# Thirty tiles of a layer's input projection in 15 pairs by Strassen's method, and the gate sums taken to the merge stage

## The chip, the cores and the metric

One core of one Trainium2 chip runs one layer of a hybrid mLSTM and windowed-attention backbone for 640 tokens (512 latent, 128 context). The metric is the device time of one execution in microseconds, the median of several runs. Five engines work side by side, each on its own queue, in that queue's order: PE (TensorE) multiplies, DVE (VectorE) and ACT (ScalarE) do elementwise work, POOL (GpSimd) and SP (SyncE) issue most of the DMAs. They meet at semaphores.

## The reference, cut to what matters

```
u    = rmsnorm(x, norm_pre_w) * (1 + scale) + shift            # 640 x 2048
shift, scale, gate = split(silu(c) @ w_ada + b_ada, 3)         # w_ada 2048 x 6144
parts = split(u @ w_in)                                        # w_in 2048 x 11792
y_b  = windowed attention of parts * silu(az)
y_a  = bidirectional mLSTM of parts * gates
merged = sigmoid(ga) * (y_a @ w_proj_a) + sigmoid(gb) * (y_b @ w_proj_b)
out  = x + gate * rmsnorm(merged @ w_out, norm_post_w)
```

Everything is float32. `u @ w_in` is the largest product; the part that concerns us is 34 of its 93 tiles of 128 columns. The `gate` third of the modulation is 2 x 2048 numbers (one row for latent tokens, one for context tokens), a product of a 2-row matrix with 2048 x 2048 of `w_ada`, needed only by the output stage.

## The kernel before, in words

PE multiplies in a reduced float32 type, so each operand is split into a high part and a low rest. u lies in SBUF transposed as XH + XL (128 partitions x 16 blocks of 128 features x 640 tokens). A **tile** is 128 columns of `w_in`: it comes in two halves of 8 feature blocks each, 512 KB, into one of four slots of RAW. For each half ACT copies RAW to WH (high part, L645, "hi"), DVE writes RAW - WH to WL (L888, "lo"), and PE multiplies WH with XH and with XL and then WL with XH (L1445, L1454): 8 blocks x 3 products x 2 token halves = 48 matmuls of 320 columns. WH and WL have two slots each, so hi of one half waits until PE has done the half two before it. A tile ends in two PSUM banks; ACT copies them to OUTS (L655) and POOL stores them to DRAM (`proj`).

The program runs in stages, and every queue follows the same order of tiles, written out by hand: the start (modulation, u), the plain tiles T_L0 to T_L1 (indices 2 to 33, 32 tiles), 32 tiles with the attention between their matmuls (L1), 24 tiles with the mLSTM (L2), 16 **merge** tiles (columns of `w_proj_a` and `w_proj_b` against y), and the **out** stage (`w_out`).

Where the weights come from matters: SP has one queue. `w_half` (L369 to L373) waits until the slot of RAW has been split (semaphore lo_done) and then issues the load. In the plain tiles of the first loop (`l0_body`) SP also issues, behind the two halves of a tile, two loads of `w_ada` (`gada_half`, L393, 512 KB each, two slots of AR). Each is the matter of one **gate step** on DVE (L1027): four multiply-adds of 128 x 512 that add two row blocks of `w_ada`, weighted by silu(c), to a running sum GACC. 32 steps make the gate sums. A load waits until the step two before it is done (semaphore gada_used). GACC goes to DRAM at the end of the plain tiles and comes back as GS in the merge stage.

In the merge stage DVE, for tile t, runs in this order: lo of the first half of tile t+1; `merge` of tile t (four products of PSUM with the sigmoid gates, L1286, and their sum into Y, L1289), which waits for the end of tile t on PE; lo of the second half of tile t+1. ACT runs the sigmoid of tile t and hi of the two halves of tile t+1. PE starts merge tile t+2 only when merge t is done (two sets of four banks).

Of the kernel before, what the change touches and what calls it, by code (L numbers as in the profile page):

```python
# [7 lines left out]
F32 = mybir.dt.float32  # L8
# [5 lines left out]
P = 128  # L14
# [24 lines left out]
T_L0, T_LM, T_L1, T_L2, T_MERGE, T_OUT, T_END = 2, 18, 34, 66, 90, 106, 122  # L39
# [54 lines left out]

C_IDENT, C_TRIF, C_TRIB, C_SEL, C_PERM, C_BAND, C_COS, C_SIN, C_END = 0, 128, 256, 384, 392, 520, 2056, 2568, 3080
# [47 lines left out]
def hybrid_layer(nc, x_prompt, x_sample, cache_k, cache_v, state_C, state_n, state_m, c, c_ctx, w_ada, b_ada,  # L143
# [4 lines left out]
    gsum = nc.dram_tensor("gsum_dram", (P, 2 * D), F32, kind="Internal").ap()  # L148
# [6 lines left out]
    with ExitStack() as ctx:  # L155
# [11 lines left out]
        Y = sb("Y", [P, KT, TOK])  # L167
        RAW = sb("RAW", [P, 4, 1024])
# [21 lines left out]
        WORK = sb("WORK", [P, 11500])  # L190

# [18 lines left out]
        AR = work(2048, "p (s n) -> p s n", s=2)  # L210
        MR = work(512)
        SCN = work(TOK)

        cursor[0] = 11500 - 2 * D
        GACC = work(2 * D, "p (v n) -> p v n", v=2)
        SQ = GACC[:, 0, :]


        XTG = WORK[:, 0:4 * TOK].rearrange("p (k t) -> p k t", k=4)
        start_raw = [RAW[:, s, :] for s in range(4)] + [AR[:, s, :] for s in range(2)]  # L220
# [3 lines left out]
        start_wl = [WL[:, 0, :], WL[:, 1, :], wide_l[:, 0:1024], wide_l[:, 1024:2048]]  # L224

# [56 lines left out]
        NPW = WORK[:, xr_at + 2 * D:xr_at + 3 * D]  # L282
        SSQ = work(20, "p (b n) -> p b n", b=5)
# [16 lines left out]
        gada_used, gacc_init, gacc_stored = sem("gada_used"), sem("gacc_init"), sem("gacc_stored")  # L300
        gacc_zero, gs_in, ones_set = sem("gacc_zero"), sem("gs_in"), sem("ones_set")
        sq_done, ms_done, rstd_done, xn_done = sem("sq_done"), sem("ms_done"), sem("rstd_done"), sem("xn_done")
# [31 lines left out]
        gate_chain, dve_chain, pool_chain = sem("gate_chain"), sem("dve_chain"), sem("pool_chain")  # L334
# [5 lines left out]
        def _(sp):  # L340
# [46 lines left out]
            for t in range(T_L0):  # L387
                in_tile(t, 0, P * (t + 2))

            def gada_half(ch, q):  # L390
                if not (isinstance(ch, int) and q < 2):
                    sp.wait_ge(gada_used, 8 * ch + (q - 1))
                sp.dma_start(AR[:, q % 2, :].rearrange("p (k n) -> p k n", k=2),  # L393
                             w_ada_v[:, 2 * q:2 * q + 2, bass.ds(512 * ch + 4096, 512)]).then_inc(gada_in[q % 2], 16)

            def l0_body(ch):
                for k in range(4):
                    in_tile(T_L0 + k, 4 * ch, 512 * ch + P * (4 + k))
                    gada_half(ch, 2 * k)
                    gada_half(ch, 2 * k + 1)  # L400

            sp.wait_ge(start_lo, N_START)
            l0_body(0)
            sp.wait_ge(scan_stored, 16 * 4)
            sp.wait_ge(scan_rows, 1)
            sp.dma_start(AC, constants[:, C_PERM:C_END]).then_inc(aconst_in, 16)
            with sp.Fori(1, 4) as ch:
                l0_body(ch)
            with sp.Fori(0, 4) as j:
                for k in range(4):  # L410
                    in_tile(T_LM + k, 4 * j, 512 * j + (COL_M + P * k))
            sp.wait_ge(gada_used, 32)
            sp.dma_start(gsum, GACC.rearrange("p v n -> p (v n)")).then_inc(gacc_stored, 16)

            def attention_loads(g):

                sp.wait_ge(gacc_stored, 16)
# [30 lines left out]
            with sp.Fori(0, 4) as h:  # L448
# [1312 lines left out]
```

## Time and profile before

| | us |
|---|---|
| median of 3 runs | 2198.33 (2198.01 to 2199.06) |
| profiled execution | 2199.19 |
| its span | 2197.4 |
| PE busy | 2118.0 (96%) |
| DVE busy | 869.7 (40%) |
| ACT busy | 645.9 (29%) |
| POOL busy | 109.8 (5%) |

The page cuts the span into 40 slices. PE is at nine tenths or more in every slice but those at the ends and two in the middle; TensorE's granted clock is full nearly throughout. DVE is busiest in the first quarter, where it takes part in the start and in the gate steps, and is under half in most of the rest. A busy PE is not yet PE at its peak, since the ends of matmuls are modelled; the pitch of its matmuls is what counts.

### The profile page before, as it was taken

To read this page: it belongs to the slowest core of one execution; us is meant where nothing else is said; L and a number is where in the kernel's file an instruction comes from. 1 tells how busy PE (TensorE), PEld (TensorE's weight loads), DVE (VectorE), ACT (ScalarE), POOL (GpSimd) and SP (SyncE) were. 2 spreads that over 40 slices of the span, in tenths; PEclk is the share of its full clock that TensorE was granted. 3 is DMA by queue.
4 is the path that set the end of the run, shared out by engine and by line. 5 is a ranking of instruction groups with operands and counts; after the bars stand their busy time and mean duration, and the time that the engine had idled before them with its cause. 6 is when DMAs were issued, how large, how long until landed. Compare 5 with 4: busy or idle time off the path is not lost.

```text
span 2197.4 us, 34026 instructions
## 1 busy us (share of the span) xinstructions
PE 2118.0 (96%) x13450; PEld 1964.7 (89%) x13450; DVE 869.7 (40%) x1674; ACT 645.9 (29%) x1046; POOL 109.8 (5%) x188
## 2 busy tenths in 40 slices
PE   5889999999999999999999989999999999999997
PEld 1559999999998999989989979999999999997885
DVE  5875655411114324324333224343434533352223
ACT  5763112221123323323333321313131422231221
POOL 2001000000000000000000000000000100000001
PEclk9999999999999999999999999999999999999998
DMA  8873755533334242232232233525252644423223
GB/s 298 272 239 115 215 172 173 142 101 100 100 120 115 67 121 68 66 112 71 76 111 68 76 118 83 160 80 155 83 154 82 199 124 120 119 89 125 77 77 143
DMA packets 295161, 273.92 MB, mean 125 GB/s; under 512 B 17920, under 2 KB 243960, under 8 KB 292640
## 3 DMA queue, kind: packets, MB, share of 16 engines
q1 hardware_dynamic: 282416, 218.21, 34.4%
q0 software_dynamic: 12656, 54.40, 6.8%
q8 instruction: 71, 1.16, 0.2%
q14 instruction: 18, 0.15, 0.0%
HBM read 232.65 MB, written 39.92 MB: 124 GB/s over the span
## 4 chain that ended last, share of the span: by engine, by line
PE 92%; DVE 3%; DMA 1%; issue 1%; ACT 1%; SPq 1%; DVEq 0%; POOL 0%; ACTq 0%; POOLq 0%
PE bank L1445 45%; PE bank L1454 22%; PE bank L1685 10%; PE bank L1555 2%; PE bank L1364 2%; PE bank L1419 2%; PE bank L1609 2%; PE bank L1600 1%; PE bank L1611 1%; PE bank L1527 1%; PE bank L1403 1%; DVE WL L906 1%; DMA Y<-in_x_prompt_dram 1%; DVE XL L906 1%; PE bank L1511 1%
## 5 line engine op out<-in xcount | busy, mean ns | idle before, releaser
L1445 PE MATMUL bank<-XH,WH 128*128 128x320 f32 x3392 | 790.1, 314 | 9.3 <-issue 9.3
L1445 PE MATMUL bank<-XL,WH 128*128 128x320 f32 x3392 | 775.7, 310 | 0.0
L888 DVE TENSOR_TENSOR WL<-RAW,WH 128x1024 fp32r<-128x1024 f32 x244 | 298.6, 1224 | 773.9 <-ACT WH L645 773.2
L645 ACT ACTIVATE WH<-RAW 128x1024 fp32r<-128x1024 f32 x244 | 258.4, 1059 | 1148.0 <-PE bank L1454 1004.0
L1445 PEld LDWEIGHTS bank<-XH,WH 128*128 128x128 f32 x3392 | 567.1, 189 | 17.7 <-issue 11.9
L1445 PEld LDWEIGHTS bank<-XL,WH 128*128 128x128 f32 x3392 | 570.0, 189 | 0.0
L1454 PE MATMUL bank<-XH,WL 128*128 128x320 f32 x3392 | 535.2, 310 | 0.0
L1454 PEld LDWEIGHTS bank<-XH,WL 128*128 128x128 f32 x3392 | 504.7, 188 | 0.0
L1685 PE MATMUL bank<-WH,XH 128*128 128x512 f32 x320 | 127.7, 399 | 3.4 <-DVE WL L888 2.5
L655 ACT ACTIVATE OUTS<-bank 128x320 f32<-128x320 f32 x180 | 67.9, 429 | 199.6 <-PE bank L1454 199.6
L1685 PE MATMUL bank<-WL,XH 128*128 128x512 f32 x320 | 124.7, 390 | 0.0
L1685 PE MATMUL bank<-WH,XL 128*128 128x512 f32 x320 | 124.7, 390 | 0.0
L516 POOL DMA_DIRECT2D proj_dram<-OUTS x90 | 49.3, 548 | 1426.9 <-ACT OUTS L655 1426.8
L1027 DVE SCALAR_TENSOR_TENSOR WORK<-WORK,VC 128x512 f32 (+1 forms) x128 | 90.4, 748 | 1.2
L1101 DVE TENSOR_SCALAR WORK<-bank,WORK 128x64 f32<-128x64 f32 x80 | 19.0, 279 | 165.0 <-PE bank L1555 165.0
L1685 PEld LDWEIGHTS bank<-WH,XH 128*128 128x128 f32 x320 | 60.1, 188 | 19.2 <-DVE WL L888 3.8
L1685 PEld LDWEIGHTS bank<-WL,XH 128*128 128x128 f32 x320 | 60.1, 188 | 14.0 <-issue 1.7
L1685 PEld LDWEIGHTS bank<-WH,XL 128*128 128x128 f32 x320 | 60.0, 188 | 12.5
L1364 PE MATMUL bank<-CK,WORK 128*128 128x128 f32 (+2 forms) x401 | 59.8, 275 | 10.9 <-DMA WORK<-in_state_n_dram 10.9
L1364 PEld LDWEIGHTS bank<-CK,WORK 128*128 128x128 f32 (+2 forms) x401 | 48.2, 143 | 14.9 <-issue 14.2
L1555 PEld LDWEIGHTS bank<-WORK 128*128 128x128 f32 x480 | 58.1, 191 | 0.0
L1555 PE MATMUL bank<-WORK 128*128 128x64 f32 x480 | 57.8, 270 | 0.0
(196 smaller groups left out, 1514.1 us busy)
## 6 DMA issues: line engine op xcount, KB each, us to landing
RAW<-in_w_in_dram SPq DMA_DIRECT2D x180, 512.0 KB, 4.2
proj_dram<-OUTS POOLq DMA_DIRECT2D x92, 320.0 KB, 2.8
WORK<-in_w_ada_dram SPq DMA_DIRECT2D x54, 512.0 KB, 4.1
RAW<-in_w_ada_dram SPq DMA_DIRECT2D x42, 512.0 KB, 5.2
RAW<-in_w_out_dram SPq DMA_DIRECT2D x32, 512.0 KB, 3.9
WORK<-proj_dram SPq DMA_DIRECT2D x20, 640.0 KB, 5.0
WORK<-proj_dram POOLq DMA_DIRECT2D x32, 320.0 KB, 4.8
RAW<-in_w_proj_a_dram SPq DMA_DIRECT2D x16, 512.0 KB, 4.0
```

The lines of the kernel that those rows point to most:

```text
L516: pool.dma_start(proj[bass.ds(row * P, P), :], OUTS[:, t % 2, :]).then_inc(spilled[t % 2], 16)
L645: nc.scalar.activation(WH[:, gs % 2, :], RAW[:, slot, :], ACT.Copy).then_inc(hi_done, 1)
L655: ins = nc.scalar.activation(OUTS[:, t % 2, n * HALF_TOK:(n + 1) * HALF_TOK], bank[2 * (t % 2) + n][:, 0:HALF_TOK], ACT.Copy)
L888: V.tensor_tensor(WL[:, gs % 2, :], RAW[:, gs % 4, :], WH[:, gs % 2, :].bitcast(F32), ALU.subtract).then_inc(lo_done, 1)
L906: V.tensor_tensor(start_wl[start_w(g)][:, 0:n], start_raw[g % START_RAW][:, 0:n], start_wh[start_w(g)][:, 0:n].bitcast(F32), ALU.subtract) ...
L1027: ins = V.scalar_tensor_tensor(acc, AR[:, q % 2, 512 * k:512 * k + 512], VC[:, at:at + 1], acc, ALU.mult, ALU.add)
L1364: return pe.transpose(out, in_, ident[0:k, 0:k])
L1419: ins = pe.matmul(bank[2 * i + n][:, 0:HALF_TOK], w[:, cs], x[:, kt, n * HALF_TOK:(n + 1) * HALF_TOK], start=(kt == 0 and wi == 0), stop=( ...
L1445: pe.matmul(banks[n][:, 0:HALF_TOK], wh[:, k, :], x[:, k0 + k, n * HALF_TOK:(n + 1) * HALF_TOK], start=(first and k == 0 and wi == 0), sto ...
L1454: ins = pe.matmul(banks[n][:, 0:HALF_TOK], wl[:, k, :], XH[:, k0 + k, n * HALF_TOK:(n + 1) * HALF_TOK], start=False, stop=(last and k == 7))
L1555: ins = pe.matmul(ab[2][:, HD * e:HD * e + HD], PT[:, e, j * P:(j + 1) * P], VA[:, vb, :], start=(m == 0), stop=(m == len(blocks) - 1))
L1685: ins = pe.matmul(bank[(5 * n + b) % 8][:, :], x[:, kt, b * P:(b + 1) * P], w[:, k, :], start=(first and k == 0 and wi == 0), stop=(last a ...
```

## The change

1. **Pairs.** Tiles 2 and 3 more stay plain (T_PAIR = 4 plain tiles). The other thirty are taken in 15 pairs of neighbouring tiles. A pair is a 2 x 2 block product: two halves of the features (even and odd blocks) times two column tiles, against two halves of the features times two halves of the tokens. Instead of eight block products of 24 matmuls it takes seven (Strassen's method in Winograd's form: A11, A12, S2, S1, S3, S4, A22, in this order). DVE makes four sums of weights per pair (S1 to S4, 128 x 1024), splits seven operands in place of four, and adds up the results from PSUM in seven sums of 128 x 320; ACT copies seven high parts and one result.
2. **Sums of u.** Four sums T1 to T4 of blocks of u are made once, split into high and low, in the memory of Y and of WORK: DVE 12 sums and 6 splits of 128 x 1280 between the plain tiles, and for T4 six sums (`t4_raw`) and two splits inside the first pair, because T4 lies where the scan's buffers were.
3. **Gate sums.** The 32 gate steps and their loads move to the merge stage, two per merge tile. The sum is kept in GS from the start, so its store and reload go. GS is cleared by POOL there, and b_ada loaded into it.
4. One table of constants (AC) is loaded by POOL behind the pairs and not by SP among the plain tiles; norm_post_w (NPW) is loaded behind the last gate step.

The core of the diff:

```
+            def pair_pieces(t, i, col, odd):
+                for x in (0, 1, 2, 3) if t == T_PAIR else (3, 0, 1, 2):
+                    n, e = x % 2, x // 2
+                    g = 2 * t + x
+                    src = w_in_v[:, e:KT:2, bass.ds(col + P * n, P)]
...
+                        if x == 0 and t > T_PAIR:
+                            sp.wait_ge(s_ready, 2 * i + (2 * t - 2 * T_PAIR))
+                        else:
+                            sp.wait_ge(lo_done, 2 * i + (g - 7 if x == 3 and t > T_PAIR else g - 3))
...
+            def gada_load(i, m):
+                sp.wait_ge(gada_used, 4 * i + (m + 3))
+                sp.dma_start(AR[:, m % 2, :].rearrange("p (k n) -> p k n", k=2),
+                             w_ada_v[:, bass.ds(2 * i, 2), 4096 + 512 * m:4608 + 512 * m]).then_inc(gada_in[m % 2], 16)
             with sp.Fori(0, 8) as i:
                 for k in range(2):
                     for x, wv in ((0, w_pa_v), (1, w_pb_v)):
                         g = 2 * (T_MERGE + k) + x
                         w_half(4 * i + (g - 3), g, g % 4, wv[:, :, bass.ds(P * k + 2 * P * i, P)])
+                    if k == 0:
+                        sp.wait_ge(ml_ya, M_HEADS + 1)
+                        sp.wait_ge(ml_state_out, 128 * M_HEADS + 16)
+                    for m in range(2 * k, 2 * k + 2):
+                        gada_load(i, m)
...
+            def pair(i, j):                      # DVE
+                s2(i, j)
+                pair_lo(i, j, PR_A12)
+                if isinstance(i, int) and j == 0:
+                    dve.wait_ge(scan_stored, 16 * 4)
+                    dve.wait_ge(cols_done, 1)
+                    for c in range(2):
+                        t4_raw(c)
+                s4(i, j)
+                pair_lo(i, j, PR_S2)
+                pair_lo(i, j, PR_S1)
+                s3(i, j)
+                sums_a(i, j)
...
+                pair_lo(i, j, PR_S3)
+                pair_lo(i, j, PR_S4)
+                sums_b(i, j)
+                pair_lo(i, j, PR_A22)
+                sum_c12(i, j)
...
+                    s1(i, j + 1)
+                    pair_lo(i, j + 1, PR_A11)
+                sum_c21(i, j)
...
+            dve.wait_ge(gacc_init, 32)
             with dve.Fori(0, 7) as i:
                 chain.enter(i, 2)
                 for u in range(2):
                     lo(i, 4, 2 * (T_MERGE + u) + 2)
                     merge(i, u)
+                    gada_step(i, 2 * u)
                     lo(i, 4, 2 * (T_MERGE + u) + 3)
+                    gada_step(i, 2 * u + 1)
                 chain.leave(7)
             lo(7, 4, 2 * T_MERGE + 2)
             merge(7, 0)
+            gada_step(7, 0)
             lo(7, 4, 2 * T_MERGE + 3)
+            gada_step(7, 1)
+            gada_step(7, 2)
+            gada_step(7, 3)
...
+            def pair_product(i, j, p):           # PE
...
+                for k in range(8):
+                    pe.matmul(out, wh[:, k, :], bh[:, k, :], start=(k == 0), stop=False)
+                    pe.matmul(out, wh[:, k, :], bl[:, k, :], start=False, stop=False)
...
+                for k in range(8):
+                    ins = pe.matmul(out, wl[:, k, :], bh[:, k, :], start=False, stop=(k == 7))
```

The semaphore gada_used starts at 4, so `gada_load` of step s (s = 4i + m, steps 2t and 2t+1 belong to merge tile t) is issued when step s-2 is done.

How the rows of a queue move, at three places. First SP's queue in the loop of the merge stage, two tiles of it, before: `proj_a` and `proj_b` are the two halves of a tile's weights, and each waits for a slot of RAW alone.

```order
L373 ISA [waits lo_done]
L373 DMA RAW<-in_w_proj_a_dram 128x8x128
L372 REGISTER_ALU
L373 DMA RAW<-in_w_proj_b_dram 128x8x128 [waits lo_done]
L372 REGISTER_ALU
L373 ISA [waits lo_done]
L373 DMA RAW<-in_w_proj_a_dram 128x8x128
L372 REGISTER_ALU
L373 DMA RAW<-in_w_proj_b_dram 128x8x128 [waits lo_done]
```

The same loop now, its second tile. The loop's next pass begins with the weights of the tile that follows.

```order
L416 ISA [waits lo_done]
L416 DMA RAW<-in_w_proj_a_dram 128x8x128
L415 REGISTER_ALU
L416 DMA RAW<-in_w_proj_b_dram 128x8x128 [waits lo_done]
L528 REGISTER_ALU
L529 ISA [waits gada_used]
L529 DMA WORK<-in_w_ada_dram 128x2x512
L528 REGISTER_ALU
L529 ISA [waits gada_used]
L529 DMA WORK<-in_w_ada_dram 128x2x512
L532 REGISTER_ALU
L532 COMPARE_AND_BRANCH
```

Two loads of `w_ada` now stand between the weights of one tile and those of the next, and each waits for DVE.

Second, DVE's queue in the same loop before, from one lo past a merge to the next two.

```order
L888 TENSOR_TENSOR WL<-RAW,WH 128x1024 [waits hi_done]
L1280 REGISTER_ALU
L1286 TENSOR_TENSOR WORK<-bank,WORK 128x320 [waits sig_done,w_used,merged]
L1286 TENSOR_TENSOR WORK<-bank,WORK 128x320 x3
L132 REGISTER_ALU
L1289 ISA [waits dve_chain]
L1289 TENSOR_TENSOR Y<-WORK 128x640
L887 REGISTER_ALU
L888 TENSOR_TENSOR WL<-RAW,WH 128x1024 [waits hi_done]
```

And now, from the last operation of a merge on.

```order
L1544 TENSOR_TENSOR Y<-WORK 128x640
L1548 REGISTER_ALU
L1549 REGISTER_ALU [waits gada_in0]
L1555 SCALAR_TENSOR_TENSOR WORK<-WORK,VC 128x512 [waits gada_used]
L1555 SCALAR_TENSOR_TENSOR WORK<-WORK,VC 128x512
L1555 SCALAR_TENSOR_TENSOR WORK<-WORK,VC 128x512 [waits gada_k]
L1555 SCALAR_TENSOR_TENSOR WORK<-WORK,VC 128x512
L1007 REGISTER_ALU
L1008 TENSOR_TENSOR WL<-RAW,WH 128x1024 [waits hi_done]
L1549 REGISTER_ALU [waits gada_in1]
L1555 SCALAR_TENSOR_TENSOR WORK<-WORK,VC 128x512 [waits gada_used]
L1555 SCALAR_TENSOR_TENSOR WORK<-WORK,VC 128x512
```

A gate step now stands on either side of the second lo.

Third, DVE's queue in the first pair: from the split of A11 to the split of S1 (the `x2` row is the splits of S2 and S1) and the sum S3. The six sums at L1145 to L1149 are T4.

```order
L1193 TENSOR_TENSOR WL<-RAW,WH 128x1024 [waits p_hi]
L1211 TENSOR_TENSOR RAW<-RAW 128x1024 [waits p_lo,s_ready]
L1193 TENSOR_TENSOR WL<-RAW,WH 128x1024 [waits p_hi]
L1145 TENSOR_TENSOR WORK<-XH,TY 128x1280 [waits cols_done,scan_stored]
L1147 TENSOR_TENSOR WORK<-XL,TY 128x1280
L1149 TENSOR_TENSOR WORK<-WORK 128x1280 [waits dve_chain]
L1145 TENSOR_TENSOR WORK<-XH,TY 128x1280
L1147 TENSOR_TENSOR WORK<-XL,TY 128x1280
L1149 TENSOR_TENSOR WORK<-WORK 128x1280 [waits dve_chain]
L1218 TENSOR_TENSOR RAW<-RAW 128x1024 [waits p_lo,s_ready]
L1193 TENSOR_TENSOR WL<-RAW,WH 128x1024 [waits p_hi] x2
L1224 TENSOR_TENSOR RAW<-RAW 128x1024 [waits p_lo]
```

The split of S2, the third of the seven products, stands behind all six.

## Rows read from the trace of the kernel before

**Rows 1.** The page: PE's and DVE's busy time, and the chain by engine.

```profile
PE 2118.0 (96%) x13450; PEld 1964.7 (89%) x13450; DVE 869.7 (40%) x1674; ACT 645.9 (29%) x1046; POOL 109.8 (5%) x188
...
PE 92%; DVE 3%; DMA 1%; issue 1%; ACT 1%; SPq 1%; DVEq 0%; POOL 0%; ACTq 0%; POOLq 0%
```

**Rows 2.** Timeline of PE, plain tiles: start us, us, line, op, count.

```profile
602.40 2.51 PE L1454 MATMUL bank<-XH,WL 128*128 128x320 f32 x16
609.44 2.51 PE L1454 MATMUL bank<-XH,WL 128*128 128x320 f32 x16
```

**Rows 3.** Groups of DVE instructions by form: busy us, mean ns | idle before.

```profile
L888 DVE TENSOR_TENSOR WL<-RAW,WH 128x1024 fp32r<-128x1024 f32 x244 | 298.6, 1224 | 773.9 <-ACT WH L645 773.2
L1027 DVE SCALAR_TENSOR_TENSOR WORK<-WORK,VC 128x512 f32 x96 | 67.8, 748 | 0.8
...
L1286 DVE TENSOR_TENSOR WORK<-bank,WORK 128x320 f32<-128x320 f32 x64 | 26.9, 483 | 67.0 <-PE bank L1454 67.0
...
L1258 DVE TENSOR_TENSOR WORK<-WORK 128x1280 f32<-128x1280 f32 x8 | 11.9, 1488 | 0.1
```

**Rows 4.** Waits of PE, from the plain tiles into the attention.

```profile
PE bank L1511 <- DMA WORK<-in_attn_sink_dram: 2.4, 1, 2.4
```

**Rows 5.** Windows of PE behind that wait: us, busy, clock, DMA, GB/s.

```profile
670.70:674.00 3.30, 3.29 (x5) 0.56 1.17 315
```

**Rows 6.** Timeline of ACT, last merge tiles and entry to the out stage.

```profile
1933.27 1.06 ACT L645 ACTIVATE WH<-RAW 128x1024 fp32r<-128x1024 f32 x1 [4.88 <-PE bank L1454]
...
1948.32 5.11 ACT L825 ACTIVATE XH<-Y 128x640 fp32r<-128x640 f32 x8
```

**Rows 7.** Timeline of DVE, the same stretch.

```profile
1926.23 1.68 DVE L1286 TENSOR_TENSOR WORK<-bank,WORK 128x320 f32<-128x320 f32 x4 [4.78 <-PE bank L1454]
...
1934.36 1.23 DVE L888 TENSOR_TENSOR WL<-RAW,WH 128x1024 fp32r<-128x1024 f32 x1 [4.35 <-ACT WH L645]
1940.31 1.68 DVE L1286 TENSOR_TENSOR WORK<-bank,WORK 128x320 f32<-128x320 f32 x4 [4.72 <-PE bank L1454]
...
1948.44 1.23 DVE L888 TENSOR_TENSOR WL<-RAW,WH 128x1024 fp32r<-128x1024 f32 x1 [4.46 <-ACT WH L645]
1949.58 5.96 DVE L1272 TENSOR_TENSOR XL<-Y,XH 128x640 fp32r<-128x640 f32 x8
1955.47 1.68 DVE L1286 TENSOR_TENSOR WORK<-bank,WORK 128x320 f32<-128x320 f32 x4
...
1957.92 1.22 DVE L888 TENSOR_TENSOR WL<-RAW,WH 128x1024 fp32r<-128x1024 f32 x1
```

**Rows 8.** Timeline of DVE, one gate step among the plain tiles.

```profile
248.94 2.86 DVE L1027 SCALAR_TENSOR_TENSOR WORK<-WORK,VC 128x512 f32<-128x512 f32 x4
```

**Rows 9.** Timeline of SP's queue behind that step.

```profile
251.96 0.37 SPq L393 DMA_DIRECT2D WORK<-in_w_ada_dram  x1
252.59 1.00 SPq L373 DMA_DIRECT2D RAW<-in_w_in_dram  x2
```

**Rows 10.** Line L373, the first of those two loads: from issue to landing.

```profile
DMA to landing us min/median/max: 5.3/5.3/5.3
```

**Rows 11.** DMA issues, plain tiles and page: KB each, median us to landing.

```profile
RAW<-in_w_in_dram SPq DMA_DIRECT2D x22, 512.0 KB, 3.7
...
WORK<-in_w_ada_dram SPq DMA_DIRECT2D x23, 512.0 KB, 4.0
...
RAW<-in_w_proj_a_dram SPq DMA_DIRECT2D x16, 512.0 KB, 4.0
```

**Rows 12.** POOL: the clearing of GACC, and its queue in the merge stage.

```profile
L533 POOL MEMSET WORK<- x1: 3503/3503/3503, 32.7 to 32.7; 128x4096 f32 x1
...
1735.98 0.55 POOL L613 DMA_DIRECT2D WORK<-gsum_dram  x1
```

**Rows 13.** Timeline of PE, entry to the out stage.

```profile
1954.13 0.39 PE L1685 MATMUL bank<-WH,XH 128*128 128x512 f32 x1
...
1960.96 1.02 PE L1703 MATMUL bank<-WORK,ONES 128*128 128x512 f32 x2
```

More of the change, by code:

```diff
@@ L385, in in_tile @@
                     w_half(lo, g, slot, w_in_v[:, 8 * x:8 * x + 8, bass.ds(col, P)])
-            for t in range(T_L0):
+            for t in range(T_PAIR):
                 in_tile(t, 0, P * (t + 2))
[L390 to L394, printed above, removed]
@@ L612, in _ @@
             pool.wait_ge(ml_state_out, 128 * M_HEADS + 16)
-            pool.dma_start(GS.rearrange("p v n -> p (v n)"), gsum).then_inc(gs_in, 16)
-            pool.dma_start(NPW, norm_post_w[0].partition_broadcast(P)).then_inc(gs_in, 16)
+            nc.gpsimd.memset(GS, 0.0).then_inc(gacc_zero, 1)
+            pool.wait_ge(gacc_zero, 1)
+            for v in range(2):
+                pool.dma_start(GS[0:1, v, :], b_ada[0:1, 4096:6144]).then_inc(gacc_init, 16)
             with pool.Fori(1, 8) as i:
@@ L636, in hi @@
                 slot = gs % 4
-                act.wait_ge(raw_in[slot], 4 * per * i + 16 * (gs // 4 + 1))
+                ex = 16 * (PAIRS // 2) if slot == 3 and gs >= 2 * T_L1 else 0
+                act.wait_ge(raw_in[slot], 4 * per * i + (16 * (gs // 4 + 1) - ex))
                 if isinstance(i, int) and per * i + gs < 2:
@@ L723, in _, with t_high @@
             tiles_evac(2)
-            for t in range(1, T_L0):
+            def t_high(n, c):
+                cs = slice(4 * c, 4 * c + 4)
+                nc.scalar.activation(TH[n][:, cs, :], TFL[n][:, cs, :], ACT.Copy).then_inc(t_hi, 1)
+            for t in range(1, T_PAIR):
                 hi(0, 0, 2 * t)
@@ L750, in soft, with attention @@
+            pair_hi(0, 0, PR_A11)
+            evac(0, T_PAIR - 1)
+            pair(0, 0)
+            with act.Fori(0, PAIRS // 2 - 1) as i:
+                for j in (1, 2):
+                    pair(i, j)
+            for j in (PAIRS - 2, PAIRS - 1):
+                pair(0, j)
+            def attention(kv):
                 def soft(u):
@@ L783, in _ @@
                         copy_pt(s - 4)
+            attention(0)
+            with act.Fori(1, KV_HEADS) as kv:
+                attention(kv)
             with act.Fori(0, M_HEADS) as h:
@@ new lines, in _ @@
+            t1_raw(1)
+            scan_decays()
+            scans(0)
+            lo(0, 0, 4)
+            scans(1)
+            scan_outputs()
+            lo(0, 0, 5)
+            t2_t3_raw(1)
+            lo(0, 0, 6)
+            t_low(1, 0, 1)
+            t_low(1, 1, 4)
+            t_low(0, 0, 2)
+            t_low(0, 1, 5)
+            lo(0, 0, 7)
+            t_low(2, 0, 3)
+            t_low(2, 1, 6)
+            dve.wait_ge(cols_psum, 1)
+            V.tensor_copy(COLS[:, :, :], bank[7][:, 0:500].rearrange("p (b c) -> p b c", b=5)).then_inc(cols_done, 1)
@@ L1046, in _ @@
+            s1(0, 0)
+            pair_lo(0, 0, PR_A11)
+            pair(0, 0)
+            with dve.Fori(0, PAIRS // 2 - 1) as i:
+                for j in (1, 2):
+                    pair(i, j)
+            for j in (PAIRS - 2, PAIRS - 1):
+                pair(0, j)
             with dve.Fori(0, KV_HEADS) as kv:
@@ L1501, in _ @@
+            for p in range(7):
+                pair_product(0, 0, p)
+            with pe.Fori(0, PAIRS // 2) as i:
+                for j in (1, 2):
+                    for p in range(7):
+                        pair_product(i, j, p)
             pe.wait_ge(cols_done, 1)
```

397 lines of the change are left out of this document (270 added, 127 removed).

## The prediction

> **What bounds the kernel now.** I read the page first: PE is busy for 96% of the span and makes 92% of the chain that ended last, DVE for 40% [rows 1]. A reader should see a kernel in which taking matmuls away shortens the chain, and in which DVE has room on average. An average is no place, so I then read the pitch of the matmuls, and the three places where the change lays work on other queues: the first pair, the merge stage, and the entries to the attention and the out stage.
>
> **What the pairs give.** In the plain tiles the last sixteen matmuls of one half start 7.04 us after those of the half before [rows 2]. A half has 48 matmuls, so one of 320 columns takes 0.1467 us, the waits between halves included. A pair has 7 x 24 = 168 of the same form instead of 192. 15 x 24 = 360 fewer matmuls at 0.1467 us are **52.8 us less**, if PE stays the bound. That seven products go into one bank each costs nothing: the out stage puts six in a row into one bank and does 30 matmuls of 512 columns in 1960.96 - 1954.13 = 6.83 us [rows 13], 0.2277 us each, and the 192 columns more for 0.081 us more are the full rate.
>
> The Trainium skill gives another price on its page "TensorE: Matmul & The Clock Gate", section "Back-to-back issue gap": columns over 2.4 GHz plus 2.5 ns, so 135.8 ns for 320 columns. By it the gain would be an estimated 48.9 us; the trace's pitch stands above it.
>
> Does PE stay the bound? A pair takes 168 x 0.1467 = 24.6 us. DVE does four sums of weights and seven splits in it (the split's row, 1.224 us [rows 3]) and seven sums from PSUM (0.483 us, as the products of the merge): 13.5 + 3.4 = 16.9 us. ACT does seven high parts of 1.06 us [rows 6]. A high part may start when the product two before it is done, 3.52 us before PE needs it; with the split behind it that takes 2.3 us, and PE wants the split only 16 matmuls later. Following the order of the queues through a pair I find at least 1 us of room at each product. The loads are asked for when a slot's last reader is done; the latest, A12, about 8 us before its use, lands in 3.7 us [rows 11]. I take **0** for this, up to 1 us a pair as the bound.
>
> **The first pair.** Of T1 to T4, 12 sums and 6 splits of 128 x 1280 at 1.488 us [rows 3], 27 us, lie among the plain tiles, which last 4 x 14.08 = 56 us; DVE has only 8 splits and the scan besides, and I take 0. T4 does not hide. With time from the start of A11: ACT empties the last plain tile and makes A12's high part by 1.9 us, DVE splits it until 3.1, makes six sums of 1.488 (12.0), then S4 (13.2) and the split of S2 (14.4). PE reaches that split after two products and 16 matmuls, at 9.4. It waits 5.0 us. What a wait does to the clock is in the trace: behind 2.4 us of waiting for a DMA [rows 4] the granted clock was 0.56 for 3.3 us [rows 5], the 1.2 GHz level for most of it, 1.5 us lost. So **+6.5 us**; between +3 (the sums overlap at their ends) and +9.
>
> **The entry to the attention.** That wait of 2.4 us, with 1.5 us of clock behind it, is for loads that SP issues when the last tile's result is in DRAM. The result now leaves by one sum of 0.48 us behind the last product, sooner than by ACT's two copies; the first attention tile waits some 0.6 us for that sum. POOL's table of constants comes at the same time as the loads. I take **-3 us**, between 0 and -4.
>
> **The merge stage.** Here the change removes a reload that nobody waits for, and adds a ring of waits. SP issues the weights of tile t+1 only behind two loads of w_ada, the second of which waits for gate step 2t-1. DVE does that step behind: lo of tile t's first half, merge t-1, step 2t-2, lo of the second half. And that first lo waits for the weights of tile t. So the time from the weights of one tile to those of the next is a sum that PE has no part in:
> - from the start of ACT's high part to DVE's lo, 1934.36 - 1933.27 = 1.09 us [rows 6, 7];
> - lo to the next operation, 1949.58 - 1948.44 = 1.14; the merge, not waiting, 1957.92 - 1955.47 = 2.45 [rows 7];
> - a gate step 2.86 [rows 8], the second lo 1.14, a gate step 2.86;
> - the step's end (248.94 + 2.86 = 251.80) to SP's load of w_ada 0.16, and to the weights behind it 0.63 [rows 8, 9];
> - issue to landing of weights that stand right behind such a load: 5.3 us [rows 10], where weights alone take 3.7 from w_in and 4.0 from w_proj_a [rows 11]; so 5.3 + 0.3 = 5.6;
> - landing to ACT's start, some 0.1.
>
> Together 18.0 us. A tile takes PE 1940.31 - 1926.23 = 14.08 us [rows 7]. Among the plain tiles the same loads cost nothing, since there a step follows the lo of its own half, a tile ahead of PE; here it follows the merge, a tile behind. Tiles 0 and 1 have their weights early; the 14 tiles from 2 to 15 come every 18.0 us instead of 14.08: 14 x 3.95 = **+55.3 us**. Bounds: weights that land in 3.7 and no handing over between queues, 15.9 (+25); another 0.9 us for loop branches, register work and shared DMA engines, 18.9 (+67). I keep to the rows, since they show this very triple of loads. Of the start: POOL clears GS in 3.5 us behind its four gate loads and loads b_ada [rows 12]; that ends near 1743, about when merge 0 may begin, so at most 1 us, once.
>
> **The entry to the out stage.** Before, PE goes on without a gap [rows 13]. Now, counted from tile 15's high part (PE ends that tile at 15.2): step 29 ends at 11.5, its successor's load (asked for then, 4.0 us [rows 11]) lands at 15.7, step 31 ends at 18.6, lo of the first w_out piece at 19.7, the first split of merged at 20.5: a wait of 5.3. The last merge comes behind eight splits of 5.96 us together [rows 7] and takes 2.45: 28.1, while the fifth block would start at 26. **+7.5 us**, between 5 and 10; ACT's eight copies (5.11 us [rows 6]) keep ahead, and NPW lands meanwhile.
>
> **Sum.** -52.8 + 6.5 - 3 + 55.3 + 7.5 = **+13.5 us**. The profiled execution took 2199.19 us, so it would take 2212.7; the median of the runs is 0.86 below it, so I forecast a median of **2212**. The merge stage alone gives back what the pairs gain, and the waits at the other places make the rest.
>
> **Rivals.**
> 1. *The gate steps hide (faster).* DVE has 2 x 1.14 + 2.45 + 5.72 = 10.5 us of work per merge tile of 14.08, so by busy time there is room, and the same loads hid among the plain tiles. If SP ran a tile further ahead, nothing would be lost there: -52.8 + 6.5 - 3 + 5 = -44, 2154 us. Against it: the order of SP's queue. The sign turns where a tile comes in under 18.0 - 13.5/14 = 17.0 us. Chance 0.06.
> 2. *The ring is shorter, 16.5 to 17.3 us*, by overlaps that single rows do not show (0.08 us at each of DVE's operations, a landing nearer 4): -7 to +4, 2191 to 2202 us. Chance 0.15.
> 3. *The pairs are not bound by PE.* One microsecond lost per pair, from hand-overs between seven products, would give +15: 2227. For it: DVE has 16.9 of 24.6 us and must meet PE seven times; against it: each high part has over a microsecond to spare. Chance 0.14.
> 4. *The clock.* Each merge tile waits about 4 us for weights, longer than the 2.4 us behind which 1.5 us were lost [rows 4, 5]. On the path, 14 times, that is 21 us more: 2233. I hold it hidden: the ring does not pass through PE, and a tile of 14.1 + 1.5 still ends over 2 us before its merge is wanted. It decides once more than 3.9 us a tile are lost. Chance 0.05. The Trainium skill's rule for this is on the page "TensorE: Matmul & The Clock Gate", section "HAM oscillation — how this bites in real kernels": a wait for a DMA in every block makes every block begin cold, and the cold time is paid each time.
>
> **The numbers.** The forecast, 18.0 us a tile give or take 0.7, has 0.60 and spans 2202 to 2222. The range that should hold 8 in 10 takes in the upper half of rival 2 and most of rivals 3 and 4: **2199 to 2230**. Differences of 0.2%, 4.4 us, are about what a measurement of this kernel tells from none. Faster by more: rival 1 and the lower end of rival 2, 0.10. Within: 0.11. Slower by more: 0.79.
>
> **What would show it.** Right: 360 matmuls fewer and a pair every 24.6 us; one wait of some 5 us in the first pair; in the merge stage the tiles 18 us apart, PE idle about 4 us in each, released by ACT's high part, which waited for a load from w_proj_a; SP waiting there for the gate steps; a wait at the entry to the out stage. Wrong: merge tiles still 14.1 us apart (rival 1), or gaps between products inside the later pairs (rival 3), or merge tiles whose matmuls run at half clock up to the end of the tile (rival 4).

## The result and the profile after

The changed kernel takes a median of 2223.79 us over four runs (2217.93 to 2226.86) against 2198.62 of the kernel before (four runs too), a ratio of 1.0112 (95% interval 1.0090 to 1.0133): slower, by 25 us. The forecast was 2212 with a range of 2199 to 2230. The time lies in the range and the change went the way that was forecast, but 12 us above the forecast, and that is more than the scatter of either kernel.

Its profiled execution took 2224.88 us, with a span of 2223.3. From the page, what answers to [rows 1]:

```profile
PE 2089.5 (94%) x13090; PEld 1931.6 (87%) x13090; DVE 1074.2 (48%) x1910; ACT 683.3 (31%) x1050; POOL 109.3 (5%) x189
...
PE 79%; DVE 8%; DMA 5%; issue 4%; ACT 2%; SPq 1%; DVEq 0%; POOL 0%; ACTq 0%; POOLq 0%
```

The 360 matmuls are gone (13450 to 13090). But PE made 92% of the chain before and makes 79% now: DVE, DMA and "issue" (waiting for nothing that the profile shows) have come onto the path. Where, the first matmul of each stage in PE's timeline tells:

| stage | before, us | after, us | difference | forecast |
|---|---|---|---|---|
| start, to the first plain tile | 174.9 | 170.6 | -4.3 | 0 |
| plain tiles and pairs | 479.2 | 433.5 | -45.7 | -45.7 |
| attention | 612.4 | 626.0 | **+13.6** | **-3.6** |
| mLSTM | 462.4 | 462.5 | +0.1 | 0 |
| merge, with the wait for the out stage | 225.3 | 284.7 | +59.4 | +60.6 |
| out stage, to the end of the span | 243.3 | 246.0 | +2.7 | +2.2 |

The forecast column is the prediction's sum cut at the same places: the 0.6 us that the first attention tile waits counts with the pairs, and the out stage's 7.5 is a wait of 5.3 and 2.2 behind it. Four of the six rows came out within 1.2 us of what was worked; the attention and the start did not. The waits of PE in the changed kernel name the places (what was waited for; us in total, times, longest us):

```profile
PE bank L1720 <- ACT WH L707: 36.4, 14, 4.0
PE bank L1720 <- issue: 21.9, 6, 4.3
...
PE bank L1800 <- DVE WL L1193: 4.6, 1, 4.6
PE bank L1997 <- DVE XL L1527: 3.7, 1, 3.7
...
PE bank L1720 <- DVE OUTS L1237: 0.8, 1, 0.8
```

The first line is the merge stage (14 tiles), the third the first pair, the fourth the out stage, the last the first attention tile. The second was this in the kernel before:

```profile
PE bank L1445 <- issue: 9.3, 3, 3.6
```

**The pairs.** Timeline of PE, after: the low matmuls of the last product of pair 0 and of pair 14 (start us, us, line, op, count).

```profile
257.25 1.34 PE L1800 MATMUL bank<-TW,WL 128*128 128x320 f32 x8
...
602.02 1.34 PE L1800 MATMUL bank<-TW,WL 128*128 128x320 f32 x8
```

(602.02 - 257.25) / 14 = 24.63 us for a pair, 0.1466 us for each of its 168 matmuls. That is the pitch of [rows 2]. PE stays the bound in every later pair.

**The merge stage.** The chain of waits of the changed kernel from the weights of one tile to those of the next (start us, us, what):

```profile
1717.75 5.40 DMA RAW<-in_w_proj_a_dram
1723.24 1.06 ACT WH L707
...
1725.48 1.69 DVE WORK L1541 x4
...
1728.04 1.42 DVE WORK L1555 x2
...
1732.04 1.34 DVE WORK L1555 x2
...
1734.98 0.37 SPq L529
1735.60 5.60 DMA RAW<-in_w_proj_a_dram
1741.30 1.06 ACT WH L707
```

From high part to high part it is 1741.30 - 1723.24 = 18.06 us, where 18.0 was forecast, and PE has no part in it. The same from the waits between 1720 and 1960 us:

```profile
DVE WL L1008 <- ACT WH L707: 104.3, 14, 8.4
...
SPq L529 <- DVE WORK L1555: 198.5, 26, 12.7
```

DVE waits for ACT's high parts and never for PE; SP waits for gate steps. Over the 14 tiles from 2 to 15 the ends of the tiles on PE lie 252.7 us apart in sum, 18.05 a tile.

### The profile page after: what moved, and what is told of

The parts are those of the page before. It is cut to its first block, busy times and chain, and to the rows that moved or that the text cites. A ratio compares the mean times of both kernels' runs of the same rounds, so it can differ in the third digit from the quotient of the medians.

```text
span 2223.3 us, 34065 instructions
## 1 busy us (share of the span) xinstructions
PE 2089.5 (94%) x13090; PEld 1931.6 (87%) x13090; DVE 1074.2 (48%) x1910; ACT 683.3 (31%) x1050; POOL 109.3 (5%) x189
## 4 chain that ended last, share of the span: by engine, by line
PE 79%; DVE 8%; DMA 5%; issue 4%; ACT 2%; SPq 1%; DVEq 0%; POOL 0%; ACTq 0%; POOLq 0%
PE bank L1720 25%; PE bank L1729 12%; PE bank L1997 10%; PE bank L1800 5%; PE bank L1794 5%; PE bank L1793 5%; DMA RAW<-in_w_proj_a_dram 3%; DVE WORK L1555 3%; PE bank L1867 2%; PE bank L1639 2%; PE bank L1694 2%; PE bank L1921 2%; PE bank L1678 1%; PE bank L1912 1%; PE bank L1923 1%
## 5 line engine op out<-in xcount | busy, mean ns | idle before, releaser
L1720 PE MATMUL bank<-XH,WH 128*128 128x320 f32 x2432 | 585.1, 322 | 59.0 <-ACT WH L707 36.4
L1720 PE MATMUL bank<-XL,WH 128*128 128x320 f32 x2432 | 566.6, 315 | 0.0
L707 ACT ACTIVATE WH<-RAW 128x1024 fp32r<-128x1024 f32 x184 | 194.7, 1058 | 1069.3 <-PE bank L1729 716.6
L1008 DVE TENSOR_TENSOR WL<-RAW,WH 128x1024 fp32r<-128x1024 f32 x184 | 224.9, 1222 | 541.5 <-ACT WH L707 536.5
L1720 PEld LDWEIGHTS bank<-XH,WH 128*128 128x128 f32 x2432 | 416.3, 194 | 72.3 <-ACT WH L707 40.0
L1720 PEld LDWEIGHTS bank<-XL,WH 128*128 128x128 f32 x2432 | 419.0, 193 | 0.0
L1729 PE MATMUL bank<-XH,WL 128*128 128x320 f32 x2432 | 384.6, 310 | 0.0
L1729 PEld LDWEIGHTS bank<-XH,WL 128*128 128x128 f32 x2432 | 361.5, 188 | 0.0
L822 ACT ACTIVATE WH<-RAW 128x1024 fp32r<-128x1024 f32 x98 | 103.9, 1060 | 196.4 <-PE bank L1800 155.1
L1193 DVE TENSOR_TENSOR WL<-RAW,WH 128x1024 fp32r<-128x1024 f32 x98 | 119.7, 1222 | 69.9 <-ACT WH L822 69.9
L1794 PE MATMUL bank<-XL,WH 128*128 128x320 f32 x360 | 106.2, 309 | 0.0
L1793 PE MATMUL bank<-XH,WH 128*128 128x320 f32 x360 | 106.2, 309 | 0.0
L1555 DVE SCALAR_TENSOR_TENSOR WORK<-WORK,VC 128x512 f32<-128x512 f32 x128 | 90.3, 747 | 3.3 <-DMA WORK<-in_w_ada_dram 1.4
L1997 PEld LDWEIGHTS bank<-WL,XH 128*128 128x128 f32 x320 | 60.7, 190 | 14.1 <-issue 1.7
L1237 DVE TENSOR_TENSOR OUTS<-bank,OUTS 128x320 f32<-128x320 f32 x105 | 50.2, 490 | 47.0 <-PE bank L1800 45.7
L1997 PEld LDWEIGHTS bank<-WH,XL 128*128 128x128 f32 x320 | 60.6, 189 | 12.8
```

Of the source, the lines that this page charges most:

```text
L707: nc.scalar.activation(WH[:, w_slot(gs), :], RAW[:, slot, :], ACT.Copy).then_inc(hi_done, 1)
L822: ins = nc.scalar.activation(WH[:, (j + p) % 2, :], pair_raw(j, p), ACT.Copy)
L1008: V.tensor_tensor(WL[:, w_slot(gs), :], RAW[:, gs % 4, :], WH[:, w_slot(gs), :].bitcast(F32), ALU.subtract).then_inc(lo_done, 1)
L1193: V.tensor_tensor(WL[:, w, :], pair_raw(j, p), WH[:, w, :].bitcast(F32), ALU.subtract)\
L1237: V.tensor_tensor(cols(*out), pair_bank(j, p)[:, 0:HALF_TOK], cols(*x), ALU.add).then_inc(done, n)
L1555: ins = V.scalar_tensor_tensor(acc, AR[:, m % 2, 512 * k:512 * k + 512], VC[:, bass.ds(2 * i + (k + 16 * v), 1)], acc, ALU.mult, ALU.add)
```

## The experiments

All times are medians; the ratio to the kernel before of the same chip stands behind, with its interval.

**1. The weights a tile ahead.** SP's loop in the merge stage, where `merge_weights(i, k)` issues the two halves of tile 2i + k:

```
-                    for x, wv in ((0, w_pa_v), (1, w_pb_v)):
...
+            merge_weights(0, 0)
...
+                    if not (last and k):
+                        merge_weights(i, k + 1)
...
                     for m in range(2 * k, 2 * k + 2):
                         gada_load(i, m)
```

> Changed kernel, but in the merge stage SP issues the weights of tile t+1 ahead of the two w_ada loads of tile t (a tile further ahead); every gate step and load is still there. Theory (the 55.6 us that the merge stage lost are a ring of waits through SP's queue): tiles 14.1 us apart in place of 18.1, the merge stage 225 to 228 us in place of 280.8, PE's waits for ACT's high part gone, the wait at the entry to the out stage still some 4 to 5 us; total 2224 - 55 = 2169, between 2164 and 2174. Rival (the gate steps' DVE time or their 16 MB of loads are themselves too much for a tile of 14 us): tiles stay above 16 us, total over 2195.

Measured: 2166.59 us (0.9855, 0.9836 to 0.9875). All merge tiles are 14.1 us apart, the stage takes 230.2 us, 4.7 of them the wait for the out stage. Every gate step and every load is still there. From the windows of PE, after and then this run (us, then PE, PEld, DVE, ACT, POOL busy, granted clock, DMA share, GB/s):

```profile
1700.00:1960.00 260.00, 223.64 (x1402) 219.96 (x1401) 147.56 (x217) 49.90 (x46) 19.66 (x31) 0.93 0.52 152
```

```profile
1700.00:1900.00 200.00, 200.00 (x1365) 200.00 (x1365) 146.83 (x217) 48.06 (x44) 15.36 (x28) 1.00 0.64 188
```

The same 217 DVE instructions in 200 us as in 260, with more DMA at a time: neither DVE nor the bandwidth held the tiles, the order of SP's queue did. The theory holds.

**2. The code moved.** PE's program, start stage:

```
             pe.wait_ge(const_in, 16)
+            for _ in range(32):
+                transpose(bank[0][:, 0:8], ident[0:8, :], 8)
             pe.wait_ge(rows_in, 16 * 5)
```

> Changed kernel with 32 tiny transposes more (8 rows each, result never used) on PE in the start stage, where PE waits for loads anyway; nothing else is different. They only move the code of all later loops by 64 instructions. Theory (the second wait for instructions at each wrap of the attention loop is there because the loop begins a few instructions ahead of a border between two fetched pieces of code): one wait of about 3 us per wrap in place of two, attention plus mLSTM some 1075 us in place of 1088.5, total lower by 12 to 16 us, 2208 to 2212. Rival (the second wait belongs to the pairs or to the loads of the changed kernel, not to the place of the code): still two waits per wrap, total 2220 to 2227.

Measured: 2210.55 us (1.0052, 1.0033 to 1.0071), 13.2 below the changed kernel, with more instructions in it. PE's timeline in the changed kernel at two wraps of the attention loop (in brackets the idle time before, and what ended it):

```profile
757.71 0.63 PE L1720 MATMUL bank<-XH,WH 128*128 128x320 f32 x1 [3.06 <-issue]
761.85 0.64 PE L1720 MATMUL bank<-XH,WH 128*128 128x320 f32 x1 [3.50 <-issue]
...
916.19 0.41 PE L1720 MATMUL bank<-XH,WH 128*128 128x320 f32 x1 [3.31 <-issue]
920.89 0.63 PE L1720 MATMUL bank<-XH,WH 128*128 128x320 f32 x1 [4.29 <-issue]
```

And the same two wraps with the code moved:

```profile
758.51 0.55 PE L1722 MATMUL bank<-XH,WH 128*128 128x320 f32 x2 [3.39 <-issue]
...
912.49 0.60 PE L1722 MATMUL bank<-XH,WH 128*128 128x320 f32 x2 [3.77 <-issue]
```

In the changed kernel one matmul runs between two waits; here there is one wait, and the matmuls go on behind it (x2 and not x1). The attention takes 610.4 us in place of 626.0: the waits fell from 21.9 to 10.3 us. Of the other 4.0 us, 0.9 are a shorter wait for a load at the stage's entry (1.6 and 0.7 us), and the rest matmuls that ran slower behind the second wait (granted clock 0.90 between 750 and 800 us in the changed kernel, 0.97 here).

The pages show what is waited for. Their row q8 counts the packets of code; first the changed kernel, then this run (packets, MB, share):

```profile
q8 instruction: 70, 1.15, 0.2%
```

```profile
q8 instruction: 67, 1.10, 0.2%
```

Three packets fewer, one for each wrap, although the code is longer. And in the trace each of these waits, here and in every other run, ends 1.2 to 1.8 us after such a packet has landed.

**3. The same place in the kernel before.** The same lines with `range(59)`, in the kernel before.

> Kernel before with 59 tiny transposes more on PE in the start stage, 118 instructions: by my count of instructions that puts the start of its attention loop at the same remainder of 256 (and of 1024) instructions as in the changed kernel. Theory (place of the code): two waits for instructions at each of the three wraps, attention plus mLSTM some 13 us longer (1088 in place of 1074.8), total 2198.6 + 13 = 2211, between 2208 and 2215. Rival (something that only the changed kernel does): one wait per wrap, total within 2 us of 2198.6. The start stage, 174.9 us here against 170.6 in the changed kernel, is read a second time: if it comes out within 1 us of 174.9, the 4.3 us belong to the change and not to the run.

Measured: 2207.79 us (1.0039, 1.0025 to 1.0053), just under the interval forecast. All three wraps wait twice; the first and the third:

```profile
810.25 0.41 PE L1447 MATMUL bank<-XH,WH 128*128 128x320 f32 x1 [3.44 <-issue]
814.95 0.43 PE L1447 MATMUL bank<-XH,WH 128*128 128x320 f32 x1 [4.29 <-issue]
...
1124.42 0.41 PE L1447 MATMUL bank<-XH,WH 128*128 128x320 f32 x1 [2.53 <-ACT OUTS L655]
1127.38 0.42 PE L1447 MATMUL bank<-XH,WH 128*128 128x320 f32 x1 [2.55 <-issue]
```

where the kernel before waited once (its first wrap):

```profile
809.64 0.56 PE L1445 MATMUL bank<-XH,WH 128*128 128x320 f32 x2 [2.92 <-issue]
```

The profile puts the wait before 1124.42 down to one of ACT's copies; but that copy ended 0.8 us earlier, and a packet of code landed 1.6 us before PE went on, as at the other wraps. The page has 74 packets where the kernel before has 71, three more again. The attention takes 623.4 us in place of 612.4. So the loss can be made in the kernel before and taken away in the changed one by the place of the code alone; pairs and gate sums have nothing to do with it but that they moved the code. The start came out at 175.2 us: the 4.3 us of the first stage belong to the change.

**4. No gate steps.** The lines `gada_load(i, m)` and `gada_step(...)` taken out.

> Changed kernel without the 32 gate steps and without their loads from w_ada: the gate is then b_ada alone, so that part of the output's modulation is left out. Theory: the merge stage takes 225 us as in the kernel before and the out stage begins without a wait, 55.6 + 6 us less: 2162, between 2158 and 2166; the waits at the wraps of the attention loop stay doubled, and attention plus mLSTM keep their 1088 us. Rival (the merge stage is also slowed by something else, such as the clearing of the sum or the pairs' use of memory): over 2170. What this run is below the run with the weights ahead is what the gate steps cost when they do not hold up the weights: I expect 5 to 9 us.

Measured: 2159.10 us (0.9814, 0.9793 to 0.9835). The merge stage takes 225.3 us, the out stage begins without a wait, the attention still takes 623.2. The gate steps with the weights ahead cost 2166.59 - 2159.10 = 7.5 us. By the two profiles 7.3 us lie at the entry to the out stage: 4.7 us of waiting and 2.6 more in the out stage behind it.

**5. A version that beats both.** Edits 1 and 2, and the last gate steps earlier:

```
-            with dve.Fori(0, 7) as i:
+            with dve.Fori(0, 6) as i:
...
+            step = 24
+            for t, steps in ((12, 3), (13, 3), (14, 2)):
+                i, u = divmod(t, 2)
+                lo(i, 4, 2 * (T_MERGE + u) + 2)
+                merge(i, u)
+                for s in range(steps):
+                    if s == 1:
+                        lo(i, 4, 2 * (T_MERGE + u) + 3)
+                    gada_step(step // 4, step % 4)
+                    step += 1
```

> A version meant to beat both kernels. The changed kernel with three edits: the weights of a merge tile ahead of the w_ada loads of the tile before it (as in the run with the weights ahead), 32 tiny transposes on PE in the start stage to move the code (as in the run with the pad), and the last two gate steps taken two tiles earlier (DVE does three steps in merge tiles 12 and 13 and two in 14, the loop before has two in each). Theory: the three add up. From the 2166.6 of the weights ahead, attention 626.0 down to 610.4 as with the pad (e1's own was 619.2, so -9), and the entry to the out stage without its wait of 4.9 us and the clock lost behind it (-7): 2151, between 2146 and 2156; ratio to the kernel before near 0.978. Rival (the wait at the out stage comes from the last merge behind eight splits and not from the gate steps): only the pad counts, 2157 to 2161.

Measured: 2149.68 us (0.9779, 0.9766 to 0.9793). The attention takes 610.3, the merge stage 225.3, and the out stage begins without a wait. This is 49 us below the kernel before: nearly what the pairs give, with the shorter start (3.7 us in its profile) among it.

**6. The clearing at the start, put back in two pieces.** POOL's program, behind RSTD:

```
+            for _ in range(2):
+                chain.link(nc.gpsimd.memset(WORK[:, 9728:11500], 0.0))
```

> Changed kernel with POOL clearing 2 x 1772 columns of memory that nobody uses (some 3.0 us) at the place in the start stage where the kernel before cleared its sum of 4096 columns in 3.50 us. Theory (the start stage became 4.3 us shorter because that clearing is gone, and while POOL clears, DVE's multiply of the rows of x stands still): DVE's multiply of 128x2048 that runs beside it takes 3 to 4.5 us in place of 1.28, and the first plain tile begins at 173.5 to 174.5 us in place of 170.6. Rival (another part of the change made the start shorter): the multiply stays at 1.3 us and the first plain tile at 170.5 to 171.3.

Measured: 2225.29 us (1.0124, 1.0106 to 1.0143); the first plain tile begins at 172.2 us, between the two theories. What the trace shows is worth more than the total. DVE's multiply in the kernel before, beside POOL's clearing of 3.50 us that began at 32.73:

```profile
32.80 4.51 DVE L948 TENSOR_SCALAR Y<-Y,RSTD 128x2048 f32<-128x2048 f32 x1
```

in the changed kernel, with no clearing:

```profile
31.95 1.28 DVE L1068 TENSOR_SCALAR Y<-Y,RSTD 128x2048 f32<-128x2048 f32 x1
```

and in this run, DVE's rows and then POOL's group (ns of the shortest, median and longest):

```profile
32.02 2.58 DVE L1070 TENSOR_SCALAR Y<-Y,RSTD 128x2048 f32<-128x2048 f32 x1
34.52 1.20 DVE L1028 TENSOR_TENSOR WL<-RAW,WH 128x1024 fp32r<-128x1024 f32 x1
...
L587 POOL MEMSET WORK<- x2: 1569/2054/2538, 31.9 to 33.6; 128x1772 f32 x2
```

The first piece (1.57 us) held the multiply; the second, of the same size, took 2.54 us, since it began at 33.6 and could not run until the multiply ended at 34.60 (34.60 + 1.57 is its end, 36.1). The split of weights beside it kept its 1.20 us. So each of the two shut the other out for nearly its whole length, and of the two halves only the first held DVE. The Trainium skill says this on its page "SBUF — State Buffer", section "Who interferes with whom": DVE in its two-port modes and GpSimd take a shared pair of ports for a whole instruction, and whoever comes second is blocked, while an operation with two SBUF inputs is only held by a GpSimd instruction that reads. The trace agrees: the multiply and the clearing block each other, whichever comes second, and the clearing, which only writes, does not hold the split with its two inputs. That a GpSimd instruction that reads would hold it, and which mode the multiply ran in, no run here shows.

**7. Eight instructions.** Edit 2 with `range(4)`.

> Changed kernel with only 4 tiny transposes more, 8 instructions, in the start stage. In the changed kernel one weight load and one matmul run between the two waits for instructions at a wrap. Theory (the loop begins just ahead of a border between fetched pieces of code): 8 instructions are enough to put the loop's start behind that border, so one wait per wrap, attention 610 to 613 us, total 2208 to 2213, as with 64 instructions. Rival (what counts is not a border but the distance, little by little): two waits still, attention over 620 us, total over 2217.

Measured: 2208.84 us (1.0055, 1.0039 to 1.0070), and the attention in 607.1 us, a little less than forecast. Each wrap waits once, 8.6 us in all. The profile puts the second down to one of ACT's copies, as in experiment 3, but here too a packet of code landed 1.6 us before PE went on:

```profile
910.27 0.55 PE L1722 MATMUL bank<-XH,WH 128*128 128x320 f32 x2 [2.62 <-ACT OUTS L717]
```

The page has 67 packets, as in experiment 2. Four tiny transposes do what 32 do, so it is a border, not a distance.

**8. The clearing later, in the kernel before.** POOL's program:

```
-            pool.wait_ge(sq_done, 5)
+            pool.wait_ge(xn_done, 5)
             nc.gpsimd.memset(GACC, 0.0).then_inc(gacc_zero, 1)
```

> Kernel before with one wait of POOL changed: it clears the gate sum (4096 columns, 3.50 us) only behind DVE's five multiplies of the rows of x, not behind the squares, and so some 16 us later; nothing else differs. Theory (that clearing is what the start of the kernel before lost, since it held one multiply for 4.51 us in place of 1.26): the five multiplies take 1.3 us each, the first plain tile begins at 170.5 to 171.5 us in place of 174.9, total 2198.6 - 4 = 2194.6, between 2192 and 2197. Rival (the rest of the shorter start has another cause, as the 1.6 us of the run with two half clearings leave open): first plain tile at 173 us or later, or another DVE operation is held by the moved clearing and the time stays 2198 to 2200.

Measured: 2194.54 us (0.9978, 0.9969 to 0.9988). The five multiplies take 1.26 to 1.29 us and the first plain tile begins at 171.3 us. The whole clearing lasts as long as before (3.52 us), beside splits of weights that it does not hold. The shorter start of the changed kernel (170.6 us, and 170.5 to 171.3 in experiments 1, 2, 4, 5 and 7) is explained: the change moved that clearing away from the multiplies.

**9. A longer mLSTM loop.** Kernel before:

```
                     half(2 * L2_TILES * h, L2_TILES * h, T_L2 + t, x)
+                    if s == 11:
+                        for _ in range(306):
+                            transpose(ab[3][:, 0:8], ident[0:8, :], 8)
```

> Kernel before with 306 tiny transposes more (8 rows each, result never used) at the end of each of the four passes of the mLSTM loop on PE: the loop's code grows from 1324 to 1936 instructions, the length of the attention loop; the added work itself costs some 20 to 30 us a pass, so the total says nothing. Theory (PE keeps a certain length of code; a loop that fits, as the one of 1324 instructions, is not fetched again, and one of 1936 is): each of the three wraps of the mLSTM loop now shows PE waiting for instructions, 2.4 to 4.8 us at the first product of the next pass, where the kernel before shows none, and the three waits of the attention loop stay. Rival (something in the attention stage, such as the DMA traffic there, makes the fetch late): no such wait at the wraps of the mLSTM loop.

Measured: 2334.20 us in one run. The three wraps of that loop, which show no wait in the kernel before, now do (PE's timeline):

```profile
1422.32 0.90 PE L1445 MATMUL bank<-XH,WH 128*128 128x320 f32 x2 [1.82 <-issue]
...
1570.04 0.89 PE L1445 MATMUL bank<-XH,WH 128*128 128x320 f32 x2 [2.02 <-issue]
...
1717.47 0.90 PE L1445 MATMUL bank<-XH,WH 128*128 128x320 f32 x2 [1.81 <-issue]
```

They are shorter than forecast. The page's queue of instructions (packets, MB, share) before and in this run:

```profile
q8 instruction: 71, 1.16, 0.2%
```

```profile
q8 instruction: 103, 1.69, 0.3%
```

Of this run's packets 28 come between 1425 and 1855 us, in the last three passes of the loop; in the kernel before, between 1385 and 1725 us, there is none. Each of the three waits ends 1.6 to 1.8 us after a packet has landed. So it is the length of a loop, and nothing in the attention stage, that brings the wait at its wrap. The lengths in the expectation count a plain float32 matmul once, where the profile shows it as two. By the profile a pass of the attention loop has 2086 matmuls and weight loads on PE, one of the mLSTM loop 1404, and one of the lengthened loop 2016.

## Why the prediction was right and where it was wrong

**Pairs, -52.8.** Right: 24.63 us a pair, 15 x (28.16 - 24.63) = 53.0. The price for an isolated matmul that the Trainium skill gives on its page "TensorE: Matmul & The Clock Gate", section "Back-to-back issue gap" (135.8 ns for 320 columns), would have made it an estimated 48.9; the trace's 0.1466 us held for the new matmuls too. Rival 3 (pairs not bound by PE) is out.

**The first pair, +6.5.** Right: one wait of 4.6 us at the split of S2 (5.0 forecast), then a stretch at a lower clock. PE's timeline and window there, after:

```profile
241.54 2.31 PE L1800 MATMUL bank<-TY,WL 128*128 128x320 f32 x8 [4.60 <-DVE WL L1193]
```

```profile
241.50:246.50 5.00, 4.96 (x23) 4.97 (x24) 4.85 (x6) 1.23 (x2) 0.00 (x0) 0.66 0.25 64
```

Eight matmuls took 2.31 us where they take 1.34 in the rows of the pairs above.

**The entry to the attention, -3, and what the forecast had for the stage.** This is the step that failed: "I take -3 us, between 0 and -4" stood for the whole attention stage, and the stage came out at +13.6. The mechanism named there is there: the wait of 2.4 us for a load is 1.6 us in the changed kernel, and with the code moved (experiment 2) it is 0.7 us and the stage takes 2.0 us less than before, while its waits at the wraps are 10.3 us against 9.3. What the prediction did not have is the term beside it. The kernel before already showed three waits for "issue" at the wraps of the attention loop, 9.3 us, and I let them stand without asking what sets them. They are fetches of code. The change made the code ahead of the loop shorter by some 900 instructions, by my count, the loop's start came to lie a few instructions ahead of a border, and each wrap waited for two pieces: 21.9 us of waiting instead of 9.3, and some 3 us of clock behind the second waits. Experiments 2, 3 and 7 show it from both sides.

**The start, 0.** Also missed: -4.3 us, for the clearing that goes. The prediction counted that clearing (3.5 us) where it came to stand, in the merge stage, and not what it had held where it stood before. At its new place it holds no DVE operation: the eight splits of y beside it take the 5.96 us of [rows 7].

**The merge stage, +55.3.** Right in its mechanism and its size: 18.05 us a tile against 18.0, 55.5 us in all, and experiment 1 takes it away by order alone. Rivals 1 and 2 are out; rival 1's remark that nothing would be lost "if SP ran a tile further ahead" is experiment 1. *Rival 4*, the clock: PE waits 0.8 to 4.0 us in each of these tiles, and the granted clock of the stage is 0.93 where it was 1.00 in experiment 1. It was not on the path, as forecast. The Trainium skill's rule on such waits (page "TensorE: Matmul & The Clock Gate", section "HAM oscillation — how this bites in real kernels") shows in that clock of 0.93, but the cold time costs nothing here, since the ring does not pass through PE.

**The out stage, +7.5.** Right in sum (59.4 - 55.5 = 3.9, and 2.7 behind it: 6.6), different in its parts. DVE's and then PE's timeline at the entry, after:

```profile
1972.37 2.86 DVE L1555 SCALAR_TENSOR_TENSOR WORK<-WORK,VC 128x512 f32<-128x512 f32 x4 [1.42 <-DMA WORK<-in_w_ada_dram]
...
1976.34 5.96 DVE L1527 TENSOR_TENSOR XL<-Y,XH 128x640 fp32r<-128x640 f32 x8
```

```profile
1977.30 0.77 PE L1997 MATMUL bank<-WH,XH 128*128 128x512 f32 x1 [3.71 <-DVE XL L1527]
```

The wait is 3.7 us and not 5.3; in experiment 1, without the ring, it is 4.7. The second wait, of 2.1 us at the fifth block, did not come: the first 12 matmuls behind the wait ran at half the clock (0.44 us apart where [rows 13] have 0.23), 2.5 us lost, and in that time the last merge was done.

In sum: the forecast's +13.5 lacked -4.3 at the start and +17.2 in the attention, and was 0.6 too high elsewhere; 13.5 - 4.3 + 17.2 - 0.6 = 25.8, and the two spans differ by 2223.3 - 2197.4 = 25.9. That 2223.8 us still lies in the range is luck in part: the range went up to 2230 for rivals 3 and 4, neither of which came true, and the miss in the attention, for which it had nothing, found room there. The changed kernel's runs scatter over 9 us, and the cause of that stays open. In every profile with the code at this place (the changed kernel and experiments 1, 4 and 6) all three wraps waited twice, but for 17.2 to 21.9 us together, so the length of the fetches may be part of it; this was not tried by itself.

## What to carry to other kernels

Two streams of loads in one queue tie their rhythms together: if the second waits for an engine that comes behind, issue the stream that the bound engine needs a step ahead. Of a loop too long to be kept, look at its wraps in the trace for waits of PE on "issue"; two in a row, with an instruction or two between, are taken away by a few harmless instructions ahead of the loop, and any edit that changes the length of the code ahead of it can bring them. And a clearing on POOL is not free beside DVE: look at what DVE does at that moment.

## What the runs showed of the hardware

- **Code is fetched in pieces, and a long loop fetches again at every wrap.** A wrap of the attention loop (2086 matmuls and weight loads on PE a pass) cost 2.6 to 3.9 us of waiting, and 4.9 to 8.6 where its start lay just ahead of a border; shorter loops, the longest of them with 1404, showed none, and that one did once it was made 2016. Each of these waits ended 1.2 to 1.8 us after a packet of code had landed. The Trainium skill says on its page "Runtime: NRT & Kernel Launch", section "Instruction fetch mechanics", that PE keeps 128 KiB of code (2048 instructions), refilled in blocks of 16 KiB (256 instructions), and that a taken branch out of what is kept has to fetch before it goes on. The trace agrees on the block: 1.16 MB in 71 packets are 16.3 KB each, and while eight of them came (660.2 to 806.9 us of the kernel before) PE did 2004 matmuls and weight loads and some 40 waits and branches, 256 to a packet. On the 2048 it agrees for the attention loop, which is longer. The lengthened mLSTM loop, 2016 and some 24 others, lies just below and is fetched anew all the same; why stays open.
- **POOL's clearing and DVE's multiply shut each other out** for whole instructions (4.51 us in place of 1.28; 2.54 in place of 1.57), while splits of weights run beside it at 1.20 us.
- **A wait of PE cost more than its length where PE was the bound.** Behind 3.7 us of waiting 12 matmuls of the out stage ran at half the clock, 2.5 us; behind the 4.6 us in the first pair the granted clock was 0.66 for 5 us, about 1.9 us (7.3 us lost there and at the first attention tile, less 4.6 and 0.8 of waiting); [rows 4, 5] had 1.5 us behind 2.4. Where PE was not the bound, in the merge stage, waits of 0.8 to 4.0 us in 14 tiles cost nothing beyond the 18.05 us of the ring.
